# Reordered vector and scalar work in a two-layer attention block, with a residual taken in eight steps instead of four

**Profiler page.** How to read it: one execution, slowest core, us unless ns; L and a number is a source line. 1 busy time by engine, 2 the same in 40 slices (tenths; PEclk the granted TensorE clock), 3 DMA queues, 4 the chain that set the end, 5 groups by cost and what they waited for, 6 DMA issues and landing times.

```text
span 2370.1 us, 33619 instructions
## 1 busy us (share of the span) xinstructions
PE 2330.1 (98%) x14448; PEld 2083.7 (88%) x14448; DVE 1792.8 (76%) x1827; ACT 1370.5 (58%) x1348; POOL 121.3 (5%) x94
## 2 busy tenths in 40 slices
PE   7999999999999999999999999999999999999999
PEld 7989999788978888888888888888889999889999
DVE  5856567675788888888888888887777676767765
ACT  5545445464577776777677767776555444645342
POOL 3001000001100000000000000000310001301000
PEclk9999999999999999999999999999999999999999
DMA  7644555463499999999999999997334654433553
GB/s 235 219 152 146 175 190 181 139 211 119 147 357 355 354 351 348 347 354 348 345 372 336 370 327 373 348 354 276 116 107 143 197 190 164 126 123 107 184 173 107
DMA packets 309691, 566.90 MB, mean 239 GB/s; under 512 B 12386, under 2 KB 137601, under 8 KB 309408
## 3 DMA queue, kind: packets, MB, share of 16 engines
q1 hardware_dynamic: 304752, 559.34, 67.6%
q10 hardware_dynamic: 4784, 5.35, 0.7%
HBM read 563.60 MB, written 1.05 MB: 238 GB/s over the span
## 4 chain that ended last, share of the span: by engine, by line
PE 89%; DVE 5%; DMA 3%; ACT 2%; issue 0%; POOL 0%; ACTq 0%; DVEq 0%; POOLq 0%
PE bank L1019 23%; PE bank L801 15%; PE bank L1037 12%; PE bank L650 9%; PE bank L785 7%; PE bank L638 6%; PE bank L253 6%; DVE wL L205 3%; PE bank L660 3%; PE bank L1370 2%; PE bank L1318 2%; ACT wH L234 2%; PE bank L626 1%; DMA raw<-in_od_moe_gu 1%; DVE arena L205 1%; DMA raw<-in_od_moe_down 1%
## 5 line engine op out<-in xcount | busy, mean ns | idle before, releaser
L205 DVE TENSOR_TENSOR wL<-raw,wH 128x2048 fp32r<-128x2048 f32 (+2 forms) x544 | 1211.4, 2235 | 347.1 <-ACT wH L234 344.6
L234 ACT ACTIVATE wH<-raw 128x2048 fp32r<-128x2048 f32 (+2 forms) x544 | 1014.5, 1867 | 490.3 <-PE bank L801 105.5
L1019 PE MATMUL bank<-wH,ra 128*128 128x512 f32 x1792 | 577.8, 393 | 1.1 <-DVE wL L205 0.5
L1019 PEld LDWEIGHTS bank<-wH,ra 128*128 128x128 f32 x1792 | 336.4, 188 | 73.4 <-DVE wL L205 2.6
L801 PE MATMUL bank<-ra,wH 128*128 128x256 f32 x2112 | 382.5, 283 | 2.7 <-DVE arena L226 2.7
L1019 PE MATMUL bank<-wL,ra 128*128 128x512 f32 x896 | 348.7, 389 | 0.0
L801 PEld LDWEIGHTS bank<-ra,wH 128*128 128x128 f32 x2112 | 329.5, 192 | 4.5 <-DVE arena L226 3.5
L801 PE MATMUL bank<-ra,wL 128*128 128x256 f32 x1056 | 298.8, 283 | 0.0
L1037 PE MATMUL bank<-wH,ra 128*128 128x512 f32 x896 | 286.9, 391 | 1.0 <-DVE wL L205 0.8
L650 PE MATMUL bank<-wH,ra 128*128 128x512 f32 (+2 forms) x800 | 220.8, 358 | 0.5 <-DVE ra L208 0.5
L801 PEld LDWEIGHTS bank<-ra,wL 128*128 128x128 f32 x1056 | 202.7, 192 | 0.0
(11 more groups left out here) (212 smaller groups left out, 2551.4 us busy)
## 6 DMA issues: line engine op xcount, KB each, us to landing
raw<-in_od_moe_gu SPq DMA_DIRECT2D x224, 1024.0 KB, 6.3
raw<-in_od_moe_down SPq DMA_DIRECT2D x112, 1024.0 KB, 6.5
raw<-in_ev_ffn_gu SPq DMA_DIRECT2D x22, 1024.0 KB, 5.1
raw<-in_ffn_w_gate SPq DMA_DIRECT2D x22, 1024.0 KB, 5.6
raw<-in_ffn_w_up SPq DMA_DIRECT2D x22, 1024.0 KB, 5.3
raw<-in_ffn_w_down SPq DMA_DIRECT2D x22, 1024.0 KB, 4.9
raw<-in_xa_wkv SPq DMA_DIRECT2D x16, 1024.0 KB, 5.3
raw<-in_od_pw_w SPq DMA_DIRECT2D x12, 1024.0 KB, 5.1
```

The lines of the kernel that those rows point to most:

```text
L205: self.op.tensor_tensor(out, a, b, op).then_inc(*self.sig.up(name))
L234: self.op.activation(out, a, ACT.Copy, **kw).then_inc(*self.sig.up(name))
L1019: m = p.op.matmul(out[:, :], a, b, start=half == 0 and c == 0 and i == 0, stop=half == 1 and c == 3 and i == 2)
```

**Old kernel.**

- Time, median of 3 runs: 2376.66 us (2371.93 to 2378.56)
- The profiled execution: 2371.93 us, span 2370.1 us
- TensorE matmul busy: 2330.1 us, 98% of the span
- VectorE busy: 1792.8 us, 76%
- ScalarE busy: 1370.5 us, 58%
- GpSimd busy: 121.3 us, 5%
- Chain that ended last: PE 89%, DVE 5%, DMA 3%, ACT 2%
- The second block's two layers: from about 1640 us to the end

**Reference program.**

```python
for l in range(DEPTH):                      # 2 layers
    xn = _rms_norm(x, attn_norm[l])
    h = xn @ w_in[l]                        # 1024 x 2916
    # five groups of 4 heads of 64: mla, fox, moba, diff, mem
    log_f = jax.nn.log_sigmoid(fox_f + fox_b_f[l])
    decay = jnp.cumsum(log_f, axis=1)
    o_a = dense_causal(q_a, k_a, v_a)                      # mla
    o_b = dense_causal(norm(q_b), norm(k_b), v_b, decay)   # fox
    o_c = moba(rope(norm(q_c)), rope(norm(k_c)), v_c)      # moba
    o_d = diff_causal(q_d, k_d, v_d, lam)                  # diff
    o_d = _rms_norm(o_d, diff_sub_norm[l]) * (1.0 - lam_init)
    o_e = memory_attention(norm(q_e), norm(k_e), v_e)      # mem
    mixed = jnp.concatenate([o_a, o_b, o_c, o_d, o_e], axis=-1)
    x = x + mixed @ w_o[l]                  # 1280 x 1024
    xn = _rms_norm(x, ffn_norm[l])
    gate = causal_dwconv(xn @ ffn_w_gate[l], ffn_conv_w[l], ffn_conv_b[l])
    x = x + (silu(gate) * (xn @ ffn_w_up[l])) @ ffn_w_down[l]
```

**Patch.** It moves steps within the lists of VectorE and ScalarE in the second block's layers; TensorE's and GpSimd's lists stay as they are, and so does what is computed. On VectorE the mean of the "diff" squares, the split at "fox_v" and its column copy go ahead of the decay and the first maximum; the low half of the transposed "fox" output goes behind the split at "mem_q" and the rope of "moba"; the final norm of chunks 2 and 3 (layer 0 only) and the split at "fox" of the output weights go ahead of the norm of the "diff" output; the splits at "moba" and "mem" both go between the low half of the "mem" output and the residual. The residual's four steps of 128 x 512 become eight of 128 x 256. ScalarE gets the matching order, and waits for two steps of the residual before each pair of chunks, by this helper that is already there:

```diff
@@ -1364,7 +1364,7 @@
         order = [(c, nb) for nb in range(8) for c in range(2)] if last else [(c, nb) for c in range(2) for nb in range(8)]
         for c, nb in order[a:b]:
             if first and c == 0 and nb % 2 == 0:
-                self.wait_bank(p, nb // 2, self.dve, ("w_o", l, "res", nb // 2))
+                self.wait_bank(p, nb // 2, self.dve, ("w_o", l, "res", nb + 1))
             ns = slice(nb * 128, (nb + 1) * 128)
             for i, (one, other) in enumerate(passes(wh[:, c, ns], wl[:, c, ns], self.X10[0][:, at + c, :], self.X10[1][:, at + c, :])):
                 m = p.op.matmul(self.banks[nb // 2][:, (nb % 2) * 256:(nb % 2) * 256 + 256], one, other,
@@ -1977,10 +1977,10 @@
         columns("fox_v")
         a.wait_ge(*dve.of((s, "ms", "mem_k")))
         self.act_turned(a, s, l, "fox")
+        blocks("in", l, "diff_v", 0)
         if l == 0:
             a.wait_ge(*pe.of("logits"))
         exp(0)
-        blocks("in", l, "diff_v", 0)
         blocks("in", l, "diff_v", 1)
         exp(1)
         columns("diff_v")
@@ -2004,8 +2004,8 @@
             a.cp(("s0", "inv"), self.inv[:, :], self.ps(("s0", "inv"))[:, 0:256])
         columns("moba_v")
         blocks("in", l, "mem_q", 0)
+        exp(6)
         self.act_out_turned(a, s, "fox")
-        exp(6)
         blocks("in", l, "mem_q", 1)
         turned(6)
         exp(7)
@@ -2027,13 +2027,12 @@
         exp(11)
         self.act_out_turned(a, s, "moba")
         turned(11)
+        self.act_out_turned(a, s, "mem")
         blocks("w_o", l, "moba")
-        self.act_out_turned(a, s, "mem")
         blocks("w_o", l, "mem")
         t = ("ffn2", l)
         for j in range(4):
-            a.wait_ge(*self.dve.of(("w_o", l, "res", j)))
-            self.act_x(a, t, "ffn_norm_2", 8 * l, j, self.X8)
+            self.act_x_pair(a, t, "ffn_norm_2", 8 * l, j, self.X8, ("w_o", l, "res"))
         hooks = {3: lambda q: self.act_fetch_memory(q, 1), 5: lambda q: self.act_memory_in(q, 1)} if l == 0 else {}
         self.act_glu(a, t, F2 // 256, self.act_conv_gate(t), (t, *self.inv_last(l)), hooks)
 
@@ -3088,12 +3087,12 @@
         self.dve_mean_heads(v, s, "mem_k", self.sq_mem.rearrange("p t n -> p (t n)"), 64)
         blocks("in", l, "fox_v", 0)
         self.dve_turned(v, s, l, "mla")
+        self.dve_mean_heads(v, s, "diff", sqh[:, :], 32)
+        blocks("in", l, "fox_v", 1)
+        columns("fox_v")
         self.dve_decay(v, s)
         top(0)
-        columns("fox_v")
         self.dve_turned(v, s, l, "fox")
-        blocks("in", l, "fox_v", 1)
-        self.dve_mean_heads(v, s, "diff", sqh[:, :], 32)
         blocks("in", l, "diff_v", 0)
         turned(0)
         top(1)
@@ -3124,9 +3123,9 @@
         value(4)
         turned(5)
         top(6)
-        self.dve_out_turned(v, s, "fox")
         blocks("in", l, "mem_q", 0)
         self.dve_rope_norm(v, s, l, "moba", 64, 1)
+        self.dve_out_turned(v, s, "fox")
         value(5)
         turned(6)
         top(7)
@@ -3147,11 +3146,11 @@
         turned(8)
         top(9)
         self.dve_turned(v, s, l, "mem")
+        final_norm(2)
+        blocks("w_o", l, "fox")
         self.dve_sub_norm(v, s, l)
         v.wait_ge(*self.pool.of(("pow", (s, "mem_q"))))
         v.ts((s, "scales", "mem_q"), self.sums["mem_q"], self.sums["mem_q"], 0.125, ALU.mult)
-        final_norm(2)
-        blocks("w_o", l, "fox")
         self.dve_out_turned(v, s, "diff")
         value(8)
         turned(9)
@@ -3165,21 +3164,20 @@
         self.dve_out_turned(v, s, "moba")
         value(10)
         turned(11)
-        blocks("w_o", l, "moba")
         value(11)
         self.dve_out_turned(v, s, "mem")
+        blocks("w_o", l, "moba")
+        blocks("w_o", l, "mem")
         t = ("ffn2", l)
         v.own()
-        for j in range(4):
-            two = self.hT[:, 2 * j:2 * j + 2, :]
-            v.wait_ge(*self.pe.of(("w_o", l, "out", j)))
-            v.tt(("w_o", l, "res", j), two, two, self.banks[j][:, :].rearrange("p (c t) -> p c t", c=2), ALU.add)
-            if j:
-                for c in (2 * j - 2, 2 * j - 1):
+        for nb in range(8):
+            v.wait_ge(*self.pe.of(("w_o", l, "out", nb // 2)))
+            v.tt(("w_o", l, "res", nb), self.hT[:, nb, :], self.hT[:, nb, :], self.banks[nb // 2][:, (nb % 2) * 256:(nb % 2) * 256 + 256], ALU.add)
+            if nb % 2 and nb > 1:
+                for c in (nb - 3, nb - 2):
                     self.dve_x(v, t, "ffn_norm_2", 8 * l, c, self.X8)
         for c in (6, 7):
             self.dve_x(v, t, "ffn_norm_2", 8 * l, c, self.X8)
-        blocks("w_o", l, "mem")
         v.fill((*t, "gz"), self.gpad[:, :, 0:2], 0.0)
         hooks = {5: lambda q: self.dve_memory_in(q, 1)} if l == 0 else {}
         self.dve_glu(v, t, F2 // 256, self.dve_conv_gate(t), t, None, hooks)
```

**Forecast.** TensorE was taken as the bound, so a move costs where its result comes after TensorE asks for it. Terms 4.3 + 3.4 + 0.6 + 0.6 = 9 us on 2376.7 gave 2385 us, range 2379 to 2391.

**After the run.** Run time went up by 0.65%.

| | before | after |
|---|---|---|
| Time, median of 5 runs each | 2376.66 us (2371.93 to 2379.78) | 2389.63 us (2386.99 to 2401.99) |
| The profiled execution, its span | 2371.93, 2370.1 us | 2385.82, 2383.9 us |
| Ratio | | 1.0065, 95% interval 1.0045 to 1.0086 |

The changed kernel is slower: 0.0065 x 2376.66 = 15.4 us (10.7 to 20.4 by the interval). The record has 23 executions of it, from 2385.6 to 2402.2 us; the ratio is not the quotient of the two medians above, which differ by 13.0 us.

The account below looks back on a forecast made before the run.

Parts of the forecast that it names:

- TensorE waits 1.8 and 2.5 us for the norm: Norm of the "diff" output, behind a weight split: TensorE waits 1.8 us (layer 1) and 2.5 (layer 0), 4.3 in sum.
- the tail costs 1.7 us a layer: FFN's second half: residual behind both splits delays GpSimd's total, for which TensorE's mean waits; 1.7 us a layer, 3.4 in sum.
- narrower steps win something back: Residual before the FFN: narrower steps win back some of its later start; no separate size given.
- The terms for decay and "fox": Attention: later decay holds the first scores' bank, "fox" transposition behind the rope holds another; each about +0.3 us a layer.

**Why the prediction was right in direction and too small.**

**Main cause.** The change put weight splits of VectorE ahead of two results that TensorE, the bound, asks for. With the norm of the "diff" output behind a 2.29 us split, TensorE waited 2.59 us in layer 0 and 1.80 in layer 1, and the stretch around it, from the output product of "mla" to that of "moba", grew by 4.3 and 2.0 us. With the norm alone put back, this stretch was 33.40 and 33.41 us again (33.4 before), and the kernel's ratio to before was 1.0043 instead of 1.0065. With the residual behind two splits, its start came 3.8 us later, counted from the same product, and the stretch from the output product of "moba" to the end of the FFN's fourth half grew by 2.1 us in each layer; the tail alone, put into the kernel before, gave the same 41.25 us against 39.1. Together that is 6.3 + 4.2 = 10.5 us, of 15.4 measured (interval 10.7 to 20.4). The rest lies in the first part of the attention, and how much of it the change causes stays open.

**The step "TensorE waits 1.8 and 2.5 us for the norm": right.** The waits were 1.80 and 2.59.

**The step "the tail costs 1.7 us a layer: the residual starts later, so GpSimd's sum of squares ends later, and TensorE's mean waits for it": the start was right, the wait was not.** The stretch grew by 2.1 us, and the residual started 13.53 us into it, forecast 13.6. But GpSimd's sum was done 1.15 us before TensorE's mean began, and TensorE did not wait for it. It waited for VectorE's low halves of the FFN's input, 2.68 us at four places, where it had waited 1.32 us for a split before. That the size came out near is luck in part. These low halves were slow too: the last four took 4.68 us together, with GpSimd's additions running the whole time, against 3.20 before, and 2.05 in the kernel before with only the eight steps put in, where GpSimd was idle for half of them.

The prediction also held that narrower steps win something back. They don't: with four wide steps behind the same splits the stretch took 41.1 us, with eight 41.25. And in the kernel before, with each split in its old place, eight steps alone cost 4.2 us a layer (43.4 and 43.3 against 39.1): the last two of GpSimd's additions then run beside VectorE's splits and take 6.42 us for 2.17, and there TensorE's mean did wait for them, 4.1 us. With the additions starting 0.29 us ahead of the split both times, one layer of another kernel (the norm and both splits in their old places, eight steps kept) showed the opposite: the additions took 4.26 us, the two splits 6.11 instead of 5.55, and the stretch 39.7 us. What decides which of the two is held up is not shown.

The Trainium skill (SBUF — State Buffer, Who interferes with whom) says that a VectorE instruction with two inputs in SBUF contends with a GpSimd one that reads SBUF, while one with at most one input in SBUF, outside the two-port modes, does not. The rows agree: GpSimd's addition at the start of the split, which has two SBUF inputs, took 3.69 us against 1.29 in the kernel before, longer by about the 2.29 of one split; in the opposite case it was the split that took 3.38. The low halves, with two SBUF inputs, stretch beside the additions, while the residual's steps, with one input in PSUM, took 0.75 us for two with GpSimd idle and beside an addition. No run here shows which engine held the port in those microseconds.

**The step that failed: every term was costed at TensorE's full clock.** The prediction counted waits and nothing behind them. In layer 0 the wait of 2.59 us was followed by 24 matmuls in 4.36 us, 2.87 before, at a mean granted clock of 0.63 of 2.4 GHz, so partly at the lower level of 1.2. In the four traces with that order they took 3.98 to 4.36 us, 1.1 to 1.5 us more, and the stretch 37.7 us each time. With matmuls put into the wait as filling, and nothing else changed, the 24 took 2.88 us and the stretch 36.2 (one execution). The Trainium skill (TensorE: Matmul & The Clock Gate, What's actually happening) says that a gate halves the array's clock by how busy it has been of late. The filled wait agrees.

**The terms for decay and "fox", 0.3 us each and layer, were mis-sized, by the same omission.** The mechanism of the first was as forecast: the wait for the second exp went, and the first scores waited 1.73 us for the bank that the decay holds. It cost 0.6 us where the clock held. But the half projection behind it took 4.0 to 4.4 us instead of 2.87 in 8 of 12 layers with that order. With the decay put back (and the residual in four steps) the stretch from the projection "diff_qk" to the third scores was 32.5 us in both layers, as before, and the falls of the clock came a few microseconds later instead: this stretch and the next, up to the output product of "mla", then took 95.3 and 93.6 us together. The bank of the "fox" transposition was waited for too, 1.43 or 1.44 us in 8 of 12 layers; with its step put back that wait went, but a layer that had it then waited 1.18 us at a later score, and its own price was not isolated. In the traces of the result these two stretches grew by 6.0 us over both layers, forecast 1.2.

**What stays open.** How much of these 6.0 us belongs to the change. Over the traces the two stretches took 89.3 to 94.1 us in six layers with the old order (mean 91.4) and 89.6 to 94.6 in ten with the whole new one (mean 93.2), in steps of some 1.5 us with the number of falls. The trace of before that the forecast stood on, 90.6 and 90.7, lies below the mean of its own order, and it was the fastest of five executions. The difference of the means, 1.85 us a layer, is within the spread, though 0.6 of it is the longer wait that every layer with the new order had. The times point the same way: less what the other two stretches grew by, the ratios leave 4.4 to 6.0 us in four kernels with the new order, and 0.8 and 3.6 in two with the old one, each uncertain by 3 to 5 us. So an estimate from both is that some 3 to 4 us over both layers belong to the change. What decides whether the clock falls behind a wait of 1.7 us wasn't settled.

**The range.** The terms forecast add up to 8.9 us, which makes 2385.6, put down as 2385. Against that stand, in the pair of traces, 6.3 us for the norm (forecast 4.3), 4.2 for the tail (3.4) and 6.0 for decay and "fox" (1.2). By the ratio the changed kernel takes 2376.66 x 1.0065 = 2392 us, a microsecond above the range's end of 2391, though the median of its five executions, 2389.63, lies inside; the forecast of 2385 stood for half of the loss. A range for a change that adds waits to TensorE had to leave room above for the clock.

**What to carry to other kernels.**

Moving a step of an engine that is off the bound is judged by one comparison: when does the bound engine ask for each result that stands behind the moved step, and does it still come before that? Where it doesn't, add to the wait the price of the clock behind it, here 1.1 to 1.5 us on the 24 matmuls that follow, and check more than one trace before a stretch in which the clock falls is used as a base. A neutral-looking change of step width can make two engines meet that passed one another before: look at what runs on GpSimd beside each split of VectorE.

**What the runs showed of the hardware that was not expected.**

- The granted clock fell behind every wait of 2.59 us in the "diff" stretch (four of four), never behind the one of 1.80 in the same stretch of layer 1 (C 35.4 in all), and behind the wait of 1.7 for the decay in 8 of 12 layers.
- Four GpSimd additions took 5.0 us together beside VectorE's residual and low halves, but the last two alone 6.42 us beside two splits of 128x2048, which took 5.55 us (4.50 in the changed kernel, where GpSimd was idle). Once, with the same 0.29 us between the starts, the additions took 4.26 us and the splits 6.11. Which engine's record starts first does not tell which is held up.
- VectorE's last four low halves of the FFN's input took 4.68 us beside GpSimd's additions and 2.05 where GpSimd was idle for half of them.
